# Moving two prompt sequences from the start of a hybrid attention kernel to the end of its pipelined block loop

## The edit

Both prompts keep their key tiles at the start. Their fronts, attentions and backs leave the start of the program and become the ninth and tenth turn of the block loop, which now runs over a list of (sequence, block). The fronts, attentions and backs themselves are unchanged. The keys of the prompts get columns of their own behind the sample's and the cached ones, where they shared the columns of sample keys 1536 to 2047 before, and the ring `cko` of the key tiles has two buffers where it had three.

```diff
@@ -298,7 +298,7 @@
     nckv_d = dout("nckv", [NP_PER_CORE * TP, 128])
     nkr_d = dout("nkr", [NP_PER_CORE * TP, 64])
 
-    NKEY = TS + PAST
+    NKEY = TS + PAST + NP_PER_CORE * TP
 
     with contextlib.ExitStack() as st:
         P = Prog(nc, st)
@@ -332,9 +332,9 @@
         w_sT_b, b_w_sT = persist("w_sT_b", [128, 512], BF16)
         b_s_b, b_b_s = persist("b_s_b", [1, 512], BF16)
         ckvT = P.sbuf("ckvT", [128, NKEY], BF16)
-        ckv_tok = P.sbuf("ckv_tok", [128, 20 * 128], BF16)
+        ckv_tok = P.sbuf("ckv_tok", [128, NKEY], BF16)
         KrT = P.sbuf("KrT", [128, NKEY], BF16)
-        b_kblk = [Buf("kblk%d" % i) for i in range(TS // QB)]
+        b_kblk = [Buf("kblk%d" % i) for i in range(NKEY // QB)]
         b_kcache = Buf("kcache")
         QpT = [persist("QpT%d" % i, [128, 4 * QB], BF16) for i in range(2)]
         QrT = [persist("QrT%d" % i, [128, 4 * QB], BF16) for i in range(2)]
@@ -362,7 +362,7 @@
         tmpa_r = Ring(P, "tmpa", 2, [128, 512], F32)
         tmpb_r = Ring(P, "tmpb", 2, [128, 512], F32)
         PT_r = Ring(P, "PT", 8, [128, 512], BF16)
-        cko_r = Ring(P, "cko", 3, [128, 192], F32)
+        cko_r = Ring(P, "cko", 2, [128, 192], F32)
         st_r = Ring(P, "st", 8, [128, 4], F32)
         st2_r = Ring(P, "st2", 8, [128, 4], F32)
         st3_r = Ring(P, "st3", 8, [128, 4], F32)
@@ -1028,7 +1028,7 @@
         seqP = []
         for i in range(NP_PER_CORE):
             seqP.append(dict(name="P%d" % i, x=xp_d, row0=i * TP, T=TP, cond=1, is_prompt=True, rope=False,
-                             has_cache=False, y=yp_d, out_row0=i * TP, kblk0=6 + i))
+                             has_cache=False, y=yp_d, out_row0=i * TP, kblk0=(TS + PAST) // QB + i))
         seqS = dict(name="S", x=xs_d, row0=0, T=TS, cond=0, is_prompt=False, rope=True,
                     has_cache=True, y=ys_d, out_row0=0, kblk0=0)
 
@@ -1078,22 +1078,21 @@
 
         work = [ktile_stages(sq_, t) for sq_ in seqP for t in range(sq_["T"] // 128)]
         work += [[late_setup]]
-        kS = [ktile_stages(seqS, t) for t in range(TS // 128)]
-        work += [front_stages(seqP[0], 0, 0)] + kS[0:6]
-        work += [attn_flat(seqP[0], 0, 0), back_stages(seqP[0], 0, 0)]
-        work += [front_stages(seqP[1], 0, 1)] + kS[6:12]
-        work += [attn_flat(seqP[1], 0, 1), back_stages(seqP[1], 0, 1)]
-        work += kS[12:16]
+        work += [ktile_stages(seqS, t) for t in range(TS // 128)]
         work += [front_stages(seqS, 0, 0)]
         emit_sched(capture(work))
-        for b in range(nblk):
+        blocks = [(seqS, b) for b in range(nblk)] + [(sq_, 0) for sq_ in seqP]
+        for g, (sq_, b) in enumerate(blocks):
             side = []
-            if b > 0:
-                side.append(back_stages(seqS, b - 1, (b - 1) % 2))
-            if b + 1 < nblk:
-                side.append(front_stages(seqS, b + 1, (b + 1) % 2))
-            emit_with_main(attn_stages(seqS, b, b % 2), capture(side, SLACK_PE, SLACK_OTHER), UNIT_US)
-        emit_sched(capture([back_stages(seqS, nblk - 1, (nblk - 1) % 2)]))
+            if g > 0:
+                psq, pb = blocks[g - 1]
+                side.append(back_stages(psq, pb, (g - 1) % 2))
+            if g + 1 < len(blocks):
+                nsq, nb = blocks[g + 1]
+                side.append(front_stages(nsq, nb, (g + 1) % 2))
+            emit_with_main(attn_stages(sq_, b, g % 2), capture(side, SLACK_PE, SLACK_OTHER), UNIT_US)
+        lsq, lb = blocks[-1]
+        emit_sched(capture([back_stages(lsq, lb, (len(blocks) - 1) % 2)]))
         P.finish()
         P.emit()
     return nc
```

## The computation

```python
def _front(x, cond, ...):
    mod = jax.nn.silu(cond) @ w_ada + b_ada
    shift, scale, gate = jnp.split(mod[:, None, :], 3, axis=-1)
    h = _rmsnorm(x, norm_g) * (1 + scale) + shift
    u, v, g_a, c_q, c_kv, k_rope, g_b = _split_in(h @ w_in)
    a_out = _chunk_mlp(u, v, w_s, b_s, g_v) * jax.nn.silu(g_a)
    q = (_rmsnorm(c_q, q_norm_g) @ w_uq).reshape(B, L, MLA_HEADS, QK_NOPE + QK_ROPE)
    ckv = _rmsnorm(c_kv, kv_norm_g)
    return gate, a_out, g_b, q[..., :QK_NOPE], q[..., QK_NOPE:], ckv, k_rope
...
# prompt: softmax over its own 256 keys, not rotated
attn = _block_attention(qn, (qr,), ((kn, kr, vv),))
# sample: softmax over its 2048 rotated keys and the 512 cached ones
attn = _block_attention(qn, (qr_rot, qr), ((kn, kr_rot, vv), (kn_c, kr_c, v_c)))
# both
y = jnp.concatenate([a_out, attn * jax.nn.silu(g_b)], axis=-1) @ w_o
x = _rmsnorm(x + gate * y, final_g)
```

## Where the time went without the edit

| | |
|---|---|
| time, median of 3 runs | 1083.12 us (1081.38 to 1086.36) |
| the profiled execution | 1086.68 us |
| its span on the slowest core (core 6) | 1085.0 us |
| spans of the eight cores | 1069.5 to 1085.0 us |
| busy: PE (TensorE) | 745.1 us (69%) |
| busy: POOL (GpSimd) | 508.0 us (47%) |
| busy: DVE (VectorE) | 443.0 us (41%) |
| busy: ACT (ScalarE) | 434.8 us (40%) |

### Its profile

The page is one execution under the profiler, slowest core; times in us unless marked ns, Lnnn a source line. Parts: engine busy times, 40 slices in busy tenths (PEclk is TensorE's granted clock), DMA queues, the critical chain, the costliest instruction groups (busy, mean ns, idle before and its releaser), DMA issues.

```text
span 1085.0 us, 13860 instructions; the slowest of 8 cores (1069.5 to 1085.0 us)
## 1 busy us (share of the span) xinstructions
PE 745.1 (69%) x4088; PEld 406.0 (37%) x4088; DVE 443.0 (41%) x959; ACT 434.8 (40%) x851; POOL 508.0 (47%) x500
## 2 busy tenths in 40 slices
PE   1243456657566475877888887887797897797955
PEld 0122233425343353453353353363362363363311
DVE  1036354443642655343542543543543534534203
ACT  0112142132321423454464554554554555554642
POOL 5312111100121002657657657667567568568791
PEclk9996686578665777898997897997998898998986
DMA  8998801021010400000200200200200200200000
GB/s 160 184 174 177 135 19 40 20 77 60 20 39 1 156 1 1 1 1 1 78 1 1 78 1 1 78 1 1 78 1 1 78 1 1 79 1 1 1 39 39
DMA packets 21817, 49.54 MB, mean 46 GB/s; under 512 B 6384, under 2 KB 8176, under 8 KB 21744
## 3 DMA queue, kind: packets, MB, share of 16 engines
q1 hardware_dynamic: 11232, 34.04, 9.3%
q0 software_dynamic: 10512, 14.62, 9.2%
HBM read 52.39 MB, written 10.88 MB: 58 GB/s over the span
## 4 chain that ended last, share of the span: by engine, by line
PE 48%; ACT 13%; issue 12%; DVE 11%; DMA 10%; POOL 6%; DVEq 0%; ACTq 0%; POOLq 0%; SPq 0%
PE p_psF L580 9%; PE p_psF L999 6%; PE p_psS L909 4%; PE p_psS L912 4%; PE p_psO L927 4%; PE p_psF L719 4%; ACT s_PT L921 3%; PE p_psF L959 3%; DVE s_hT L568 3%; PE p_psF L618 3%; DMA s_sgbT<-w_ada 3%; DMA s_mixB<-w_ada 3%; DMA s_xin<-xs 2%; POOL s_acc L934 2%; PE p_psF L610 2%
## 5 line engine op out<-in xcount | busy, mean ns | idle before, releaser
L934 POOL TENSOR_TENSOR s_acc<-s_acc,s_PT 128x512 f32<-128x512 f32 x308 | 363.1, 1204 | 147.8 <-ACT s_PT L921 92.0
L921 ACT ACTIVATE s_PT<-p_psS 128x512 bf16<-128x512 f32 x328 | 187.4, 594 | 164.6 <-PE p_psS L912 133.6
L927 PE MATMUL p_psO<-s_PT,s_ckv_tok 128*128 128x512 bf16 x328 | 132.4, 404 | 74.6 <-ACT s_PT L921 55.1
L580 PE MATMUL p_psF<-s_hT,s_w_in_b 128*128 128x256 bf16 x1120 | 132.3, 276 | 10.8 <-DVE s_hT L568 6.8
L909 PE MATMUL p_psS<-s_QpT,s_ckvT 128*128 128x512 bf16 x328 | 133.5, 407 | 3.4 <-DVE s_QpT L881 3.4
L912 PE MATMUL p_psS<-s_QrT,s_KrT 128*128 128x512 bf16 x328 | 133.0, 405 | 0.0
L580 PEld LDWEIGHTS p_psF<-s_hT,s_w_in_b 128*128 128x128 bf16 x1120 | 110.1, 99 | 37.1 <-issue 17.6
L552 ACT ACTIVATE s_xn<-s_xin 128x1024 bf16<-128x1024 f32 x40 | 42.2, 1055 | 190.1 <-PE p_psT L561 118.5
L568 DVE TENSOR_SCALAR s_hT<-p_psT,s_g1T,s_shT 128x128 bf16<-128x128 bf16 x320 | 90.9, 333 | 53.8 <-PE p_psT L561 53.3
L927 PEld LDWEIGHTS p_psO<-s_PT,s_ckv_tok 128*128 128x128 bf16 x328 | 33.4, 102 | 146.8 <-issue 121.5
L639 POOL CAST s_ckv_tok<-s_cko 128x128 bf16<-128x128 f32 x20 | 6.1, 305 | 140.8 <-DVE s_cko L630 95.6
(11 more groups left out here) (166 smaller groups left out, 1092.2 us busy)
## 6 DMA issues: line engine op xcount, KB each, us to landing
s_xin<-xs SPq DMA_DIRECT2D x32, 512.0 KB, 3.4
ys<-s_yres SPq DMA_DIRECT2D x16, 512.0 KB, 2.7
s_xin<-xp SPq DMA_DIRECT2D x8, 512.0 KB, 15.7
s_w_in_b<-w_in POOLq DMA_DIRECT2D x8, 448.0 KB, 28.6
s_w_o_b<-w_o POOLq DMA_DIRECT2D x8, 256.0 KB, 11.3
yp<-s_yres SPq DMA_DIRECT2D x4, 512.0 KB, 2.8
s_xn<-w_ada POOLq DMA_DIRECT2D x4, 256.0 KB, 22.9
s_QpT<-w_ada POOLq DMA_DIRECT2D x4, 256.0 KB, 24.6
```

What stands on the lines that cost most here:

```text
L580: P.op("pe", lambda e, kc=kc: e.matmul(ps[0:ncols, pcol:pcol + QB], lhsT=w_in_b[:, kc * WIN + col0:kc * WIN + col0 + ncols], rhs=hT[:, kc ...
L921: P.op("act", lambda e: e.activation(out=pt[:, :], in_=ps[:, :], func=AF.Exp), reads=[b_ps], writes=[b_pt])
L927: P.op("pe", lambda e: e.matmul(po[:, :], lhsT=ckv_tok[:, tcol:tcol + 128], rhs=pt[:, :], start=first, stop=last), reads=[b_k, b_pt], writ ...
L934: P.op(eng, lambda e: e.tensor_tensor(out=ac[:, :], in0=ac[:, :], in1=pt[:, :], op=ALU.add), reads=[b_pt, b_ac], writes=[b_ac])
```

## On the chip

The edit saved 3.7% of the run time.

The kernel with the change took 1044.03 us (median of 10 runs) beside 1084.7 us for the kernel before (10 runs in the same sessions); the ratio is 0.9627, with a 95% interval of 0.9605 to 0.9649. The change made it 3.7% faster, 40.7 us by the medians. The profiled execution took 1045.76 us, with a span of 1044.1 us on its slowest core, core 6. The work did not shrink: the counts of matmuls and of VectorE, ScalarE and GpSimd instructions are the same, and PE is busy 732.5 us where it was busy 745.1 us, on a core whose mean granted TensorE clock was 0.848 after and 0.838 before.

A forecast was written before the change was run, and what follows sets the result against it. It took the start as bound by dependent chains on PE, DVE and ACT, sample blocks by PE, the last by POOL's sums. Terms -162 + 25 + 89 = -48 us gave 1035 us, between 1008 and 1062 in 8 cases of 10.

The forecast's parts named there:

- The prediction's costs at the end: Last sample block and what follows it: 25 us lost beside the first prompt's front, 89 us more behind that block.
- its gain at the start: Start, up to the first sample block: it begins near 274 us instead of about 436, 162 us gained for both prompts.
- 10 us for input loads: Start: allowance of 10 us for input loads that still share the queues with weights.
- 102 us for the sixteen sample key tiles: Start: sixteen sample key tiles one after another take 102 us.
- 6.35 us each: Start: price of one key tile, from three tiles ending 19.05 us after one another in the kernel before.
- 55 us for a front: Front of sample block 0, and the second prompt's at the end: 55 us whole, 38 us from last tile to rope matmuls.
- The prediction's way to a slower kernel: Key tiles at 9 us (two `cko` buffers, POOL's order), lone front 70: about 1092 us; slower by over 0.5% given 0.05.
- 25 us for the last sample block: Last sample block: with the first prompt's front beside it, it takes 81 us instead of 56, 25 us lost.
- 89 us behind it: Behind the last sample block: post steps, backs and second prompt's front take 116 us where 26.5 stood, 89 more.
- 8.8 predicted: Behind the last sample block: post steps take 8.8 us, as in the kernel before.
- the back up to the second prompt's load: Behind the last sample block: 8.3 us, PE's part of a 17.7 us back, before the second prompt's front.
- -48 us: Whole kernel: sum of -162 at the start, +25 for the last block and +89 behind it, giving 1035 us.

## Looking back

### Why the prediction was right, and where its sum was off

**Main cause.** The change is faster because the two prompts' fronts, attentions and backs left a start in which no engine is full (PE, the busiest, worked 214 of 377 us), and cost less at the end than they had cost there. From the traces, the first sample block begins 146.6 us earlier (293.3 us, not 439.9), while the last sample block grows by 22.8 us and what follows it by 82.6 us: -41.2 us, for a measured 40.7 us (1084.7 to 1044.03). With the two prompt turns left out the kernel took 940.18 us in one run, so the prompts cost 104 us at the end, beside 144 us at the start.

**The gain is the first prompt's.** With only one prompt moved the kernel took 1039.43 us, no slower than with both. The first one moved saves 87.3 us at the start; its front stands beside the last sample block, in which POOL with its sums had been busy for 49 of 56 us, and costs 23 us there, and a post step and a back cost 19 more. The second, moved as well, saves 59.3 us at the start and costs 63.8 us at the end, where only four units of attention stand beside its front: from its input load (950.17 us) to the post step behind it (998.68) are 48.5 us, those units included, and PE is busy for 44.7 of the 65 us around it. The prediction's costs at the end can be split by prompt, 42 us (25 for the front, 17.1 for a post step and a back) and 72 us (55 and 17.1), for 42.0 and 63.8 measured; its gain at the start was one sum for both, 162 us, which hid that half of the change pays nothing. The second prompt was never moved alone.

**What stands beside a front.** A front costs 23 us beside the last sample block's 40 units, and takes 48.5 us with four units in it. Of kernels in which the most-contended engine changes over time, the Trainium skill's page "Perfetto Trace Analysis" says, in its section Optimization Strategy, that "performance may be improved by interleaving those regimes". The traces here agree where there is something to interleave with, by the 23 and 48.5 us.

**The start: right mechanism, one term too small.** The prediction put 10 us for input loads behind the start of the cache load (106.85 us in the trace after), 102 us for the sixteen sample key tiles, at 6.35 us each, and 55 us for a front, and so the first sample block at 274 us. Measured were 15.8 us to the first tile (122.6), which starts only after the cached keys have landed and been transposed, 120.5 us for the tiles (122.6 to 243.1) and 50.2 us from there to the first block (293.3). So the tiles are the term that was mis-sized, by 19 us.

The 6.35 us were no price of a whole tile. They are the mean of the last three steps of a batch of six tiles, recorded beside a prompt's front. The last norm of the batch ran at 312.43 us, ahead of these steps, so they hold no norm, and VectorE's copies for the last tile are done as the third step (5.5 us) begins. The step right before them, with that norm among its copies, took 8.3 us (306.51 to 314.85 in the trace before), so the trace before the change held the higher price. In the kernel after, eight steps in a row take 8.4 to 8.7 us: VectorE makes two copies, waits 1.3 to 1.6 us for ScalarE, spends 0.75 us on the norm, and only then makes the other six. Earlier, from 131.53 to 149.08 us, the tiles stand 5.8 us apart, each with its norm too, and the wait ahead of the norm is at most 0.53 us; the granted TensorE clock is nearly the same (0.58, and 0.60 from 165 to 233 us). So neither the norm itself nor the clock makes the difference. With an order in which the norm stands ahead of the copies the tiles ran 6.98 us apart and the kernel took 1037.41 us, 7 us less than with the change alone. That order moved other instructions too, and what would bring all tiles to 5.8 us was not tried.

**What did not do it.** The prediction's way to a slower kernel had key tiles at 9 us because of two cko buffers, and a lone front of 70 us. The tiles came near that pace, for another reason: with the old order, the new columns and two cko buffers the kernel took 1086.11 beside 1084.58 us (ratio 0.9992 to 1.0023), and a step from tile to tile took 8.3 us with a norm that waits and 6.35 without one, as with three cko buffers. The lone front took 48.5 us.

**A repeated gap and its cause.** VectorE's wait of 1.3 to 1.6 us repeats in eight tiles in a row, and with another order, in the same buffers, the tiles ran 8.4 and then 6.98 us apart. Of the same gap repeating on the engine that should be saturated, the Trainium skill's page "Perfetto Trace Analysis" says, in the section Optimization Strategy, that it can mean that there is not enough SBUF or PSUM for the next tile. VectorE was far from saturated here (59 of the 121 us from 122 to 243 us), and the order alone gave back a part. Space may have a part all the same: ScalarE's square, with which the norm begins, waits itself until PE's transposes free one of two xn buffers, and 1.26 us of wait stayed in the other order. A third xn buffer was not tried.

**The end: right, a little too dear.** Predicted were 25 us for the last sample block and 89 us behind it; measured, 22.8 and 82.6 us. The parts behind it, in order: post steps 6.8 us (8.8 predicted), the back up to the second prompt's load 8.4 (8.3), the front 48.5 (55), post steps and back 20.5 (17.1), post steps and last back 25.0 (26.5). The blocks 0 to 6 did not change, 562.8 and 563.0 us. The start's gain fell 15 us short of the forecast (146.6 and not 162): the first block began 19 us later than forecast, and in the kernel before it had begun 4 us later than assumed. The end took back 9 us less than forecast (105.4 and not 114). So -48 us came out as -41; that the two misses partly cancel is luck.

### What to carry to other kernels

When work moves from a stage in which every engine waits to another place, price each moved piece by what stands beside it there: the first prompt's front beside 40 units cost 23 us, the second's with four beside it took 48.5, and only the first move paid. A price per tile read from the last tiles of a batch, whose norms are done, is not the price of a whole tile (6.35 us, where the step before took 8.3); look in the timeline for all of its instructions before it is multiplied by sixteen. In a list that is sorted by modelled durations, an instruction that waits on another engine, sorted into the middle of a burst, can add its wait to every turn; two durations that gave another order were worth 7 us here.

### What was not expected of the hardware

Nothing in the runs needed a behaviour of the chip that the trace before had not shown. In the timelines read here VectorE did not pass over an instruction that waited: six copies whose input was ready stood 1.28 us behind a norm that waited for ScalarE, in the kernel before (at 312.43 us) as in the one after (at 188.00 us).
